# A hybrid encoder layer: attention's projection columns for all tiles ahead of the recurrences, the sample tile first

## The chip, the cores and the metric

The kernel runs on one core of one Trainium2 chip. The metric is the device time of one launch in microseconds (us), the median of several runs. A change of under 0.5% (7 us) cannot be told from none with so few runs.

## What is computed

One layer for two request groups: a prompt of 1024 tokens and a sample of 32 tokens with a cache of 256 past keys. All numbers are float32.

```python
z = x @ w_in                     # (T,1024)@(1024,3252), after a first layer norm
# group A: indexer scores -> top_k of admissible keys -> softmax attention over them
iscore = sum_h wi * relu(qi @ ki.T * D_I**-0.5)      # topk 256 (prompt), 72 (sample)
ya = softmax(where(selected, q @ k.T * HD_A**-0.5)) @ v
# group B: gated linear attention; group C: conv + mLSTM; both carry a state along the tokens
yb, yc = gla(qb, kb, vb, lg), mlstm(conv(cc), vc)
y = concat(ya, yb, yc) @ w_out;  x1 = LN(ALPHA * x + y)
x2 = LN(ALPHA * x1 + MoE(x1))    # router, top 2 of 16 experts inside one group of 4
```

A query sees keys up to the end of its own 64-token chunk, so key counts grow with the tile: 128, 256, ... 1024.

## The kernel before, in words

`trunk` does everything up to the router, `experts` the mixture and the last norm. Each engine has one hand-ordered program, and the engines meet at semaphores.

The tokens are cut into nine tiles `t`: eight of 128 prompt tokens and, last, the sample's 32 (`NPT`, `NT`). A tile goes through strands, generators that exist once per engine with the same slots: `project` (first norm, `w_in` in eight column cuts `CUTS`, turning of q, k and index vectors, indexer scores), `select` (VectorE: 32 rounds of MAX8 and MATCH_REPLACE8 on the scores, L947 and L948, for tiles with over 256 keys), `recur` (groups B and C), `attend` (the four heads in slots 0 to 9, then from slot 10 `w_out`, L1350, residual, second norm) and `route`. `tile_strands` (L338) runs them in passes of `SLOTS_T` = 18 slots: in pass t the engine takes, slot by slot, `attend(t-1)`, `route(t-2)`, `recur(t)`, `project(t+1)` and `select(t)`. So a tile's selection has one pass, the one between its projection and its attention, and the last passes carry the sample alone.

`w_in` is streamed again for every tile, in halves of four of its eight 128-row blocks, through `NWIN` = 3 buffers `win` on the queue of SyncE (SP). Each half is used in one slot (L1249; L1252 for the sample). Two PSUM banks `Z` are taken in turn by the cuts, turns and scores; ScalarE copies them out. `RA` and `RB` serve `recur`; `SC`, `TA`, `MA`, `lm` and `yT` are shared by a tile's heads and its `w_out` part. x after the first norm is stored to `x0_d`, for the residual. Cut 0 of the next tile may only be copied into `zqk` when the last tile's stores of k, v and index keys have landed (`kv_stored`).

```python
for t in range(NT + 2):
    weave([strand(u) for strand, u in ((f_attend, t - 1), (f_route, t - 2), (f_recur, t),
                                       (f_project, t + 1), (f_select, t)) if 0 <= u < NT])
```

Of the kernel before, what the change touches and what calls it, by code (L numbers as in the profile page):

```python
# [22 lines left out]
D = 1024  # L23
# [18 lines left out]
TOKENS = SEQ + SMP  # L42
MORE = -(-(TOKENS - CAP) // 128)
# [13 lines left out]
WCUT = max(b - a for a, b in zip(CUTS, CUTS[1:]))  # L57

# [9 lines left out]

def tokens(t):
    return 128 if t < NPT else SMP  # L70


def keys(t):
    return 128 * (t + 1) if t < NPT else PAST + SMP


def selects(t):

    return keys(t) > (TOPK_P if t < NPT else TOPK_S)
# [44 lines left out]
def build(nc, a, o):  # L124
    ctx = ExitStack()
    with ctx:

        x1_d = nc.dram_tensor("x1_rows", [TOKENS + SPARE, D], F32, kind="Internal").ap()
        acc_d = nc.dram_tensor("sum_rows", [TOKENS + SPARE, D], F32, kind="Internal").ap()
# [30 lines left out]
SLOTS_T = 18  # L160
ORDER = [0, 1, 7, 4, 5, 2, 3, 6]


def weave(strands):
    for _ in range(SLOTS_T):
        for strand in strands:
            next(strand, None)
    for strand in strands:
        assert next(strand, "over") == "over"


CUT_SLOT = [2 * c + 2 for c in range(NCUT)]
LN0_SLOT = 11
CHOOSE_SLOT = 2
PLACE_SLOT = 3
TURN_SLOT = [6, 8]
SCORE_SLOT = [10, 10, 12, 12, 14, 14, 16, 16]
ROUNDS = [0, 1, 1, 2, 2, 3, 2, 3, 2, 3, 2, 2, 4, 2, 2, 1, 0, 0]
NWIN = 3
LOGIT_SLOT = [0, 1, 3, 5]  # L180


def prob_slot(h, v):

    return 2 * h + 1 + v


def bank_uses(t):

    uses = [("x", 0), ("x", 1)]  # L190
    for s in range(1, SLOTS_T):
        if s in CUT_SLOT:
            uses.append(("cut", CUT_SLOT.index(s)))
        if s in TURN_SLOT:
            uses.append(("turn", TURN_SLOT.index(s)))
        uses += [("score", v) for v in range(len(score_units(t))) if SCORE_SLOT[v] == s]
    return uses


def use(t, what, which):  # L200

    return 2 + sum(len(bank_uses(u)) for u in range(t)) + bank_uses(t).index((what, which))


def trunk(nc, a, o, win, ident, ones, chosen_sum, expert, before, token_gate, ps, x1_d, acc_d, slot_d):
    ctx = ExitStack()
    S = semaphores(nc, ctx)
    x0_d = nc.dram_tensor("x0_rows", [TOKENS, D], F32, kind="Internal").ap()
    with ctx:
        def sb(name, shape, dt=F32):  # L210
# [17 lines left out]
        ln0g, ln0b = sb("ln0g", [128, D]), sb("ln0b", [128, D])  # L228
        ln1g, ln1b = sb("ln1g", [128, D]), sb("ln1b", [128, D])
# [9 lines left out]
        xT = sb("xT", [128, KD, 128])  # L239
        zqk = sb("zqk", [128, 2 * WA])  # L240
        zix = sb("zix", [128, 2 * H * DI])
        zw = sb("zw", [128, 2, H])
# [12 lines left out]
        qT = sb("qT", [128, 2, 2, 128])  # L255
        qiT = sb("qiT", [128, 128])
# [25 lines left out]
        qkT = sb("qkT", [128, 4, 128])  # L282
        att = sb("att", [128, H, 128])
# [12 lines left out]
        mi = sb("mi", [128, H, 128])  # L296
        mm = sb("mm", [128, H, 128])
# [8 lines left out]
        RA, RB = ps[1][:, 0:512], ps[1][:, 512:1024]  # L306
        SC = ps[2]
# [4 lines left out]
        cache_loads += [(cach[:, :, WA + DI * h:WA + DI * h + DI], a["cache_kidx"][0, 0].rearrange("(b p) d -> p b d", p=128)) for h in range(H)]  # L312
        vec_loads = [
# [5 lines left out]
            (vc[:], a["cache_v"][0, 0].rearrange("(b p) h d -> p b (h d)", p=128)),  # L319
            (ln1g[:], bc(a["ln1_g"][0])), (ln1b[:], bc(a["ln1_b"][0])),  # L320
# [4 lines left out]
        grp = lambda t: "p" if t < NPT else "s"  # L325
# [12 lines left out]
        def tile_strands(f_attend, f_route, f_recur, f_project, f_select):  # L338

            weave([f_project(0)])  # L340
# [4 lines left out]
        def nothing(t):  # L345
            return iter(())
# [5 lines left out]
        def _(sp):  # L352
            def load_x(t):
                n = tokens(t)
                if t >= 2:
                    sp.wait_ge(S(f"x0_stored{t % 2}"), 16 * (t // 2))
                    sp.wait_ge(S("p_ps"), use(t - 2, "x", 1) + 1)
# [1641 lines left out]
```

## Time and profile before

| | |
|---|---|
| runs | 1384.53, 1388.47, 1391.79 us (median 1388.47) |
| the profiled execution | 1388.47 us; its span from first to last instruction 1376.8 us, 11.7 us lie around it |
| busy in the span | TensorE (PE) 1194.2 us, VectorE (DVE) 726.7, ScalarE (ACT) 408.2, GpSimd (POOL) 406.0 |
| trunk | start to the last `route` matmul at 1062 us |
| experts and last norm | from 1074 us to the end |

A row of a timeline is start, duration, engine, line, operation, output<-inputs, shape and count; the idle time before it and what ended that stand in brackets. A float32 matmul shows as two records, a transpose as one. The granted clock of TensorE is 1.00 at its upper level, 2.4 GHz, and 0.50 at 1.2 GHz; a stage's figure is the mean. Ends of matmuls are modelled, so durations of small ones overlap; differences of starts are used where it matters.

### The profile page before, as it was taken

The page shows a single profiled execution, that of the slowest core. Times are in us where ns is not written, and L with a number is a line of the kernel's source. Part 1 is how long each engine was busy: PE and PEld are TensorE (multiplying, and loading weights), DVE is VectorE, ACT ScalarE, POOL GpSimd, SP SyncE. Part 2 cuts the span into 40 slices and gives each one's busy share as a digit, 9 for nine tenths or more (in the row PEclk, how much of TensorE's full clock was granted, in tenths as well). Part 3 has the DMA queues.
Part 4 walks back from the last instruction along what each step waited for, and adds up shares of the span by engine and source line. Part 5 has one row for each costly group of instructions (what it writes and reads, how often), then busy time and mean ns, then how long its engine had stood idle before and what let it go on. Part 6 is the DMA issues. An engine that isn't in the chain of part 4 may idle for free. (4 is left out here: it accounts for less than half of the span.)

```text
span 1376.8 us, 16707 instructions
## 1 busy us (share of the span) xinstructions
PE 1194.2 (87%) x6141; PEld 798.3 (58%) x6141; DVE 726.7 (53%) x1742; ACT 408.2 (30%) x861; POOL 406.0 (29%) x439
## 2 busy tenths in 40 slices
PE   5899799999999999999999979859973499999960
PEld 2466475565665575575566548535642477877840
DVE  0013323677877879789789979994263000000006
ACT  1142332532531531532432243214211121122116
POOL 7112105315215305404601440121022233233216
PEclk9999899999999999899989966865575699999985
DMA  8975753753543553542535333330001699999935
GB/s 260 319 258 169 294 182 106 235 175 128 191 155 118 194 161 102 176 140 92 165 109 161 107 131 112 115 131 16 16 31 25 143 318 307 314 303 298 295 84 211
DMA packets 151781, 235.63 MB, mean 171 GB/s; under 512 B 22859, under 2 KB 125170, under 8 KB 151570
## 3 DMA queue, kind: packets, MB, share of 16 engines
q1 hardware_dynamic: 139394, 203.09, 45.4%
q0 software_dynamic: 10544, 31.06, 9.1%
q8 instruction: 50, 0.82, 0.2%
q10 hardware_dynamic: 1760, 0.40, 0.1%
q14 instruction: 33, 0.27, 0.1%
HBM read 206.97 MB, written 31.74 MB: 173 GB/s over the span
## 5 line engine op out<-in xcount | busy, mean ns | idle before, releaser
L1249 PE MATMUL bank_pair<-win,xT 128*128 128x384 f32 (+3 forms) x1024 | 394.2, 535 | 15.1 <-DMA win<-in_w_in 14.1
L1249 PEld LDWEIGHTS bank_pair<-win,xT 128*128 128x128 f32 x1024 | 197.6, 201 | 158.2 <-issue 70.4
L947 DVE MAX8 top<-score 128x8 f32<-128x384 f32 (+6 forms) x201 | 175.0, 871 | 4.2
L948 DVE MATCH_REPLACE8 score<-top,score 128x384 f32<-128x384 f32 (+6 forms) x201 | 171.9, 855 | 0.0
L1350 PE MATMUL bank_pair<-w_out,yT 128*128 128x512 f32 x256 | 117.0, 611 | 0.0
L598 POOL TENSOR_TENSOR small<-small,pexp 128x4 f32<-128x4 f32 (+1 forms) x9 | 9.4, 1045 | 321.9 <-DVE small L1137 321.9
L1350 PEld LDWEIGHTS bank_pair<-w_out,yT 128*128 128x128 f32 x256 | 49.2, 195 | 62.4 <-issue 60.7
L1721 DVE TENSOR_TENSOR hT<-gate,bank_pair 128x160 f32<-128x160 f32 x32 | 10.3, 321 | 129.4 <-ACT gate L1679 129.4
L1316 PEld LDWEIGHTS bank_pair<-va,pT 128*128 128x128 f32 (+1 forms) x296 | 47.2, 231 | 29.8 <-ACT pT L655 18.2
L1201 PE MATMUL bank_pair<-ident,lm 128*128 128x128 f32 (+2 forms) x156 | 29.6, 325 | 39.8 <-POOL lm L540 20.1
L1316 PE MATMUL bank_pair<-va,pT 128*128 128x64 f32 (+1 forms) x296 | 51.2, 320 | 12.4 <-ACT pT L655 12.4
L1622 POOL DMA_INDIRECT xg<-x_rows,id_h x32 | 29.3, 915 | 101.6 <-PE bank_pair L1741 94.9
L1757 PE MATMUL bank_pair<-xgT,wg 128*128 128x160 f32 x384 | 57.3, 302 | 0.1
L1757 PEld LDWEIGHTS bank_pair<-xgT,wg 128*128 128x128 f32 x384 | 53.1, 190 | 5.1 <-issue 4.5
L1757 PE MATMUL bank_pair<-xgT,wu 128*128 128x160 f32 x384 | 56.1, 299 | 0.0
L629 POOL TENSOR_SCALAR rel<-rel,zw 128x512 f32<-128x512 f32 (+4 forms) x33 | 45.3, 1372 | 34.1 <-ACT rel L752 32.0
L1757 PEld LDWEIGHTS bank_pair<-xgT,wu 128*128 128x128 f32 x384 | 53.5, 190 | 0.0
L1725 DVE TENSOR_SCALAR rows_b<-bank_pair,w_b 128x256 f32<-128x256 f32 x16 | 7.7, 484 | 86.0 <-PE bank_pair L1774 86.0
L1290 PE MATMUL bank_pair<-kT,qT 64*128 64x512 f32 (+3 forms) x96 | 49.9, 635 | 2.5 <-DVE small L974 2.5
L1201 PEld LDWEIGHTS bank_pair<-ident,lm 128*128 128x128 f32 (+2 forms) x156 | 21.2, 175 | 52.3 <-issue 43.9
L1679 ACT ACTIVATE gate<-bank_pair 128x160 f32<-128x160 f32 x32 | 9.7, 303 | 138.2 <-PE bank_pair L1757 138.2
L561 POOL DMA_INDIRECT slot_tokens<-token_gate,slots_i x18 | 18.4, 1022 | 99.6 <-DVE chosen_sum L1056 77.3
(350 smaller groups left out, 2053.5 us busy)
## 6 DMA issues: line engine op xcount, KB each, us to landing
win<-in_w_in SPq DMA_DIRECT2D x90, 768.0 KB, 4.3
win<-in_w_in SPq DMA_DIRECT2D x18, 1024.0 KB, 5.4
win<-in_w_in SPq DMA_DIRECT2D x18, 840.0 KB, 5.1
win<-in_w_in SPq DMA_DIRECT2D x18, 800.0 KB, 4.3
wg<-in_w_exp_gate SPq DMA_DIRECT2D x12, 1024.0 KB, 17.6
wu<-in_w_exp_up SPq DMA_DIRECT2D x12, 1024.0 KB, 22.8
wd<-in_w_exp_down SPq DMA_DIRECT2D x12, 1024.0 KB, 17.9
x<-in_x_prompt SPq DMA_DIRECT2D x8, 512.0 KB, 6.6
```

Source lines behind the costliest of these rows:

```text
L561: pool.indirect_dma_start(out=slot_d, out_offset=bass.IndirectOffsetOnAxis(ap=slots_i[0:n, t, k:k + 1], axis=0), in_=token_gate[0:n, t, k, ...
L629: ins = G.tensor_scalar(r if h else sc, r, zw[0:n, t % 2, h:h + 1], None, ALU.mult)
L947: step(V.max(top8[0:n], sc))
L948: step(V.match_replace(sc, top8[0:n], sc, NEG))
L1201: tr = lambda out, in_: E.transpose(out, in_, ident[0:in_.shape[0], 0:in_.shape[0]])
L1249: last = mmul(zb[0:n, 0:w], xT[:, kk, 0:n], win[:, i % NWIN, k, 0:w], start=(kk == 0), stop=(kk == KD - 1))
L1290: last = mmul(SC[0:n, c:c + w], qT[b:b + HA, t % 2, h // 2, 0:n], kt[b:b + HA, h // 2, c:c + w], start=True, stop=True)
L1316: last = mmul(MA[0:n, HA * h:HA * h + HA], pT[0:kb, g % 2, b - b0, 0:n], vv[:, HA * h:HA * h + HA], start=(b == 0), stop=(128 * b + kb == K))
L1350: last = mmul(SC[0:n, 512 * c:512 * c + 512], yT[:, k, 0:n], w_out[:, k, 512 * c:512 * c + 512], start=(k == 0), stop=(k == KD - 1))
L1622: pool.indirect_dma_start(out=xg[e % 2][0:HALF, b, :], out_offset=None, in_=x1_d, in_offset=bass.IndirectOffsetOnAxis(ap=id_h[b][:, e, 0:1 ...
L1721: V.tensor_tensor(hT[:, f, :], gate[:, f, :], GU[f][:, CAP:2 * CAP], ALU.mult).then_inc(S("h_ready"), 1)
L1757: last = E.matmul(GU[f][:, CAP * m:CAP * m + CAP], w[:, k, 128 * f:128 * f + 128], xgT[:, e % 2, k, :], start=(k == 0), stop=(k == KD - 1))
```

## The change

The sample becomes tile 0 and prompt tile t-1 becomes tile t. `project` is cut in two. The new strand `pre` does first norm, cuts 0 and 1 (q, k, v, index columns) and the turns for all nine tiles, one tile every three ticks, from a resident copy `wa` of those 932 columns that lies in the later space of `w_out`. `project` keeps the six other cuts; it reads the normed x back from `x0_d` and turns it a second time. `attend` is cut into `heads` and `mix`. Every strand of a tile now starts at its own tick of one table (`STARTS`, a tick is a slot; `pass_at(q)` = 35 + 18 q); `heads` and `select` run ahead of the tile's recurrence, and a selection is spread over `SELECT_TICKS` ticks. Queries of all tiles are kept (`qT`, where the heads' result `ya` then lies too). `zqk` and `zix` share space with `qk` and `qkT`, the second `xT` with `mi` and `mm`, and `ln1` is loaded over `ln0`. The `w_out` load stands behind the sample's `project` on SP's queue.

```diff
-SLOTS_T = 18
-ORDER = [0, 1, 7, 4, 5, 2, 3, 6]
-CUT_SLOT = [2 * c + 2 for c in range(NCUT)]
-SCORE_SLOT = [10, 10, 12, 12, 14, 14, 16, 16]
-ROUNDS = [0, 1, 1, 2, 2, 3, 2, 3, 2, 3, 2, 2, 4, 2, 2, 1, 0, 0]
+PASS = 18
+FIRST_PASS = 35
...
+KINDS = ("heads", "mix", "route", "recur", "pre", "project", "select", "late")
+STARTS = {
+    "heads": [15, 21, 27, 38, 48, pass_at(2), pass_at(4), pass_at(6), pass_at(8)],
+    "mix": [pass_at(t + 1) + 10 for t in range(NT)],
+    "route": [pass_at(t + 2) for t in range(NT)],
+    "recur": [pass_at(t) for t in range(NT)],
+    "pre": [3 * t for t in range(NT)],
+    "project": [28] + [pass_at(t - 1) for t in range(1, NT)],
+    "select": [10, 14, 24, 24, 31, 42, pass_at(2) - 9, pass_at(4) - 8, pass_at(6) - 8],
+    "late": [27, 33, pass_at(8)],
+}
+SELECT_TICKS = [1, 0, 0, 10, 13, 21, 36, 36, 36]
...
+ORDER = [7, 4, 5, 2, 3, 6]
+HALF_SLOT = [1, 2, 3, 4, 5, 6, 7, 8, 10, 11, 15, 16]
...
+        flat = w_out[:].rearrange("p k n -> p (k n)")
+        wa = [flat[:, KD * CUTS[j]:KD * CUTS[j + 1]].rearrange("p (k n) -> p k n", k=KD) for j in range(2)]
...
+            def pre(t):
...
+                    if s == 4:
+                        sp.wait_ge(S("x0_ready"), t + 1)
+                        sp.dma_start(x0_d[row0(t):row0(t) + n], x0[0:n, t % 2, :]).then_inc(S(f"x0_stored{t % 2}"), 16)
+                    if s == 5 and t + 2 < NT:
+                        load_x(t + 2)
...
+                    if s == 8:
+                        sp.wait_ge(S("p_copied"), zuse("pre", t, "cut", 1) + 1)
+                        sp.dma_start(kout[0, 0, r0:r0 + n].rearrange("s h d -> s (h d)"), zqk[0:n, WA:2 * WA]).then_inc(S("kv_stored"), 16)
...
+                if i == 1:
+                    sp.wait_ge(S("p_ps"), zuse("pre", NT - 1, "cut", 1) + 1)
+                    sp.dma_start(w_out[:], a["w_out"][0].rearrange("(k p) n -> p k n", p=128)).then_inc(S("w_out_loaded"), 16)
...
+                for s in range(span):
+                    for _ in range(rounds * (s + 1) // span - rounds * s // span):
                         step(V.max(top8[0:n], sc))
                         step(V.match_replace(sc, top8[0:n], sc, NEG))
```

What it moves shows at three places.

TensorE at the start, from the first tile's turned x on; `lm` holds the cache's keys, `x` the normed tile, `xT` (and `mimm`) its turned form. Before:

```order
1 L1201 MATMUL bank_pair<-ident,lm 128x128 x6
2 L1201 MATMUL bank_pair<-ident,x 128x128 x8
3 L1249 MATMUL bank_pair<-win,xT 128x512 x8
4 L1249 MATMUL bank_pair<-win,xT 128x420 x8
5 L1249 MATMUL bank_pair<-win,xT 128x384 x8
6 L1201 MATMUL bank_pair<-ident,zqk 128x128 x4
```

and with the change, two tiles later in its program:

```order
24 L1353 MATMUL bank_pair<-ident,x 128x128 x8
25 L1388 MATMUL bank_pair<-w_out,mimm 128x420 x8
26 L1463 MATMUL bank_pair<-kiTs,qiT 32x288
27 L1353 MATMUL bank_pair<-ident,qk 128x128 x4
28 L1463 MATMUL bank_pair<-kiTs,qiT 32x288
29 L1388 MATMUL bank_pair<-w_out,xT 128x512 x8
30 L1353 MATMUL bank_pair<-ident,qkT 128x128 x2
```

Tile 2's x (row 24) now stands ahead of tile 1's second cut (row 25), tile 2's first cut (row 29) follows, and the sample's scores (rows 26 and 28) lie between.

VectorE in the last pass that selects over 1024 keys; `mw`, `att`, `qk`, `gS` and `small` belong to the recurrence. Before:

```order
991 L974 TENSOR_SCALAR small<-small 128x1
992 L1102 SCALAR_TENSOR_TENSOR qk<-zg,dec 128x256
993 L1103 TENSOR_TENSOR qk<-zg,dec 128x256
994 L1104 TENSOR_TENSOR gS<-gS_p,ecol 128x192
995 L947 MAX top<-score 128x8
996 L948 MATCH_REPLACE score<-top,score 128x1024
```

with two more such pairs up to the recurrence's next step (row 1001); with the change:

```order
1054 L1086 MAX top<-score 128x8
1055 L1087 MATCH_REPLACE score<-top,score 128x1024
1056 L1254 SCALAR_TENSOR_TENSOR qk<-zg,dec 128x256
1057 L1255 TENSOR_TENSOR qk<-zg,dec 128x256
1058 L1256 TENSOR_TENSOR gS<-gS_p,ecol 128x192
1059 L1086 MAX top<-score 128x8
1060 L1087 MATCH_REPLACE score<-top,score 128x1024
1061 L1260 TENSOR_TENSOR small<-bank_pair,bif 128x8
```

One or two rounds stand between two steps instead of up to three; the 32 rounds of this tile are spread over two passes.

TensorE at the end of the trunk; `wr` is the router, `yT` turned y or x1. Before, the sample's last head, `w_out` and router close it:

```order
732 L1316 MATMUL bank_pair<-vc,pT 32x64 x2
733 L1316 MATMUL bank_pair<-va,pT 32x64
734 L1201 MATMUL bank_pair<-ident,y 128x32 x8
735 L1356 MATMUL bank_pair<-w_out,yT 32x256 x32
736 L1201 MATMUL bank_pair<-ident,lm 128x32 x8
737 L1373 MATMUL bank_pair<-wr,yT 32x16 x8
```

and with the change the last prompt tile's:

```order
768 L1581 MATMUL bank_pair<-wr,yT 128x16 x8
769 L1590 MATMUL bank_pair<-chosen_sum,ones 128x16
770 L1591 MATMUL bank_pair<-small,upper_x 128x16
771 L1353 MATMUL bank_pair<-ident,qT 128x128 x2
772 L1353 MATMUL bank_pair<-ident,y 128x128 x6
773 L1558 MATMUL bank_pair<-w_out,yT 128x512 x16
774 L1353 MATMUL bank_pair<-ident,lm 128x128 x8
```

No heads stand between the second last tile's router (row 768) and the last tile's `w_out` (row 773) any more; its heads moved into the pass before.

## Rows read from the trace of the kernel before

**Rows 1.** Stages: us, busy PE, PEld, DVE, ACT, POOL, clock, DMA share, GB/s

```profile
0.00:76.10 76.10, 52.99 (x148) 28.91 (x149) 3.58 (x10) 11.23 (x24) 28.87 (x65) 0.98 0.92 294
76.10:149.40 73.30, 70.40 (x311) 46.64 (x311) 23.95 (x59) 25.64 (x50) 14.98 (x16) 0.95 0.61 204
149.40:345.60 196.20, 186.63 (x819) 117.16 (x820) 102.72 (x296) 67.97 (x143) 58.49 (x59) 0.98 0.55 186
345.60:558.00 212.40, 208.54 (x891) 128.77 (x890) 172.16 (x431) 73.66 (x153) 71.55 (x75) 0.96 0.49 158
558.00:800.80 242.80, 231.31 (x952) 145.16 (x952) 209.15 (x428) 82.06 (x162) 80.16 (x77) 0.92 0.40 131
800.80:927.80 127.00, 101.99 (x871) 73.14 (x871) 112.47 (x206) 39.35 (x95) 24.52 (x29) 0.70 0.37 120
927.80:1015.50 87.70, 77.22 (x320) 50.73 (x319) 37.25 (x132) 26.52 (x52) 10.31 (x17) 0.60 0.04 13
1015.50:1074.50 59.00, 25.44 (x173) 15.62 (x173) 23.18 (x105) 7.11 (x25) 13.42 (x15) 0.56 0.13 33
1074.50:1376.80 302.30, 239.68 (x1666) 192.13 (x1666) 42.28 (x77) 74.62 (x158) 103.75 (x89) 0.90 0.91 259
```

**Rows 2.** Timeline of TensorE, first and second pass

```profile
54.52 20.91 PE L1249 MATMUL bank_pair<-win,xT 128*128 128x384 f32 x64 [0.38 <-ACT zr L655]
...
76.66 1.04 PE L1201 MATMUL bank_pair<-ident,x 128*128 128x128 f32 x8
...
78.62 9.85 PE L1249 MATMUL bank_pair<-win,xT 128*128 128x512 f32 x24
```

**Rows 3.** Groups of VectorE: count, busy us, mean ns, idle before

```profile
L947 DVE MAX8 top<-score 128x8 f32<-128x384 f32 (+6 forms) x201 | 175.0, 871 | 4.2
L948 DVE MATCH_REPLACE8 score<-top,score 128x384 f32<-128x384 f32 (+6 forms) x201 | 171.9, 855 | 0.0
...
L947 DVE MAX8 top<-score 128x8 f32<-128x1024 f32 x32 | 39.2, 1224 | 0.7
L948 DVE MATCH_REPLACE8 score<-top,score 128x1024 f32<-128x1024 f32 x32 | 38.7, 1208 | 0.0
```

**Rows 4.** GpSimd's L484 (ns min/median/max); DMA issues: count, KB, us to landing

```profile
L484 POOL TENSOR_TENSOR x<-x,ln0g x9: 2342/2347/2353, 8.9 to 759.8; 128x1024 f32<-128x1024 f32 x8, 32x1024 f32<-32x1024 f32 x1
...
win<-in_w_in SPq DMA_DIRECT2D x90, 768.0 KB, 4.3
...
x<-in_x_prompt SPq DMA_DIRECT2D x8, 512.0 KB, 6.6
x_rows<-x SPq DMA_DIRECT2D x8, 512.0 KB, 7.9
w_out<-in_w_out SPq DMA_DIRECT2D x1, 4096.0 KB, 15.4
...
out_k_p<-zqk SPq DMA_DIRECT2D x8, 128.0 KB, 4.5
```

**Rows 5.** Timeline of TensorE, last passes of the trunk

```profile
940.34 3.78 PE L1290 MATMUL bank_pair<-kT,qT 64*128 64x512 f32 x4
944.05 1.97 PE L1316 MATMUL bank_pair<-va,pT 128*128 128x64 f32 x8
945.81 1.06 PE L1201 MATMUL bank_pair<-ident,yT 128*128 128x128 f32 x4
...
991.26 9.19 PE L1350 MATMUL bank_pair<-w_out,yT 128*128 128x512 f32 x16
...
1000.76 7.13 PE L1350 MATMUL bank_pair<-w_out,yT 128*128 128x512 f32 x16
...
1015.56 1.09 PE L1201 MATMUL bank_pair<-ident,lm 128*128 128x128 f32 x4 [4.57 <-POOL lm L540]
...
1029.73 0.59 PE L1383 MATMUL bank_pair<-small,upper_x 128*128 128x16 f32 x2
...
1061.66 0.29 PE L1382 MATMUL bank_pair<-chosen_sum,ones 128*32 128x16 f32 x2 [4.21 <-DVE small L1038]
```

More of the change, by code:

```diff
@@ L200, in use, with half_slots, cut_slots, logit_slot @@
-def use(t, what, which):
-    return 2 + sum(len(bank_uses(u)) for u in range(t)) + bank_uses(t).index((what, which))
+RECUR_SLOTS = 16
+def half_slots(t):
+    return [1 + i // 2 for i in range(2 * NCUT2)] if sample(t) else HALF_SLOT
+def cut_slots(t):
+    return half_slots(t)[1::2]
+def logit_slot(t, h):
+    return h if len(block_groups(t)) == 1 else (0, 1, 3, 5)[h]
+def prob_slot(t, h, v):
+    return h + 1 if len(block_groups(t)) == 1 else 2 * h + 1 + v
+def heads_slots(t):
+    return prob_slot(t, H - 1, len(block_groups(t)) - 1) + 2
@@ new lines, in in_order, with mixes_before, heads_before, residuals_before @@
+def in_order(uses):
+    table = {}
+    for tick in range(TICKS):
+        for at, k, t in strands(KINDS):
+            for what, which in uses(k, t, tick - at):
+                table[k, t, what, which] = len(table)
+    return table
+Z_USE = in_order(z_uses)
+R_USE = in_order(r_uses)
+def mixes_before(t):
+    return sum(at < STARTS["heads"][t] for at in STARTS["mix"])
+def heads_before(t):
+    return sum(at <= STARTS["mix"][t] for at in STARTS["heads"])
+def residuals_before(t):
+    return 0 if t == 0 else QS + 2 * (t - 1)
@@ L883, in recur @@
                     yield
-            tile_strands(attend, route, recur, project, nothing)
+            weave({"heads": heads, "mix": mix, "route": route, "recur": recur, "pre": pre, "project": project, "select": select})
         @block.vector
@@ new lines, in select @@
+                rounds = (TOPK_S if sample(t) else TOPK_P) // 8
+                span, first = SELECT_TICKS[t], len(score_units(t))
+                if t == 1:
+                    dve.wait_ge(S("slots_cleared"), 48)
+                if not selects(t):
+                    step(V.memset(sc, 0.0))
+                    step(V.memset(corner, NEG))
+                    yield
+                    return
+                for _ in range(first):
+                    yield
+                dve.wait_ge(S("rel_used"), units_before(t + 1))
@@ new lines, in columns @@
+            def columns(t, j, zb, xt, w, k0):
+                n, width, qs = tokens(t), CUTS[j + 1] - CUTS[j], quarters(j)
+                for k in range(w.shape[1]):
+                    kk = k0 + k
+                    if not sample(t):
+                        last = mmul(zb[0:n, 0:width], xt[:, kk, 0:n], w[:, k, 0:width], start=(kk == 0), stop=(kk == KD - 1))
+                        continue
+                    for q in range(QS):
+                        last = mmul(zb[SMP * q:SMP * q + SMP, 0:qs[q + 1] - qs[q]], xt[:, kk, 0:n],
+                                    w[:, k, qs[q]:qs[q + 1]], start=(kk == 0), stop=(kk == KD - 1))
+                return last
```

727 lines of the change are left out of this document (402 added, 325 removed).

## The prediction

> **What bounds the kernel now.** I read the stages first [rows 1]. The trunk ends at 1062 us with the sample's last placement matmul [rows 5]; the 302 us after it, experts and last norm, keep their instructions and their order, so I leave them as they are. In the trunk four stages differ. From 0 to 76 us TensorE (PE) is busy 53 us while the DMA engines are at 0.92: the first tile waits for weights. From 149 to 558 PE is busy 395 of 409 us at a clock near 0.97, VectorE (DVE) 275: PE is the bound. From 558 to 928 DVE is busy 322 of 370 us, and PE's clock falls to 0.92 and then 0.70: selection over 640 to 1024 keys has overtaken PE, and PE, waiting for the recurrence's steps that stand behind the rounds, loses its clock as well. From 928 to 1074 nothing is left to fill PE: one full tile's attention and then the sample's pass through a chain at clock 0.60 and 0.56. Selection is 175.0 + 171.9 = 347 us of DVE [rows 3], and until 149 us DVE has only 27.5 us of work [rows 1]. So there is room: DVE's idle start can take work from DVE's full end.
>
> How much room? Busy PE times granted clock, stage by stage to 1074 us, is 51.9 + 66.9 + 182.9 + 200.2 + 212.8 + 71.4 + 46.3 + 14.2 = 847 us [rows 1]. That is PE's work at full clock, an estimate. The change removes none of it and adds the second turning of x, at 1.04 us a tile [rows 2] about 9 us: 856. Loads of `w_in` shrink by the two attention cuts, eight tiles' worth, but DMA does not bind after 76 us (share 0.37 to 0.61), so I cost that at nothing.
>
> **The start, up to the first full projection.** A 384-column cut at full rate is 16 records of 20.91/64 = 5.2 us, the 512-column one 16 of 9.85/24 = 6.6 us, the 420-column one by its width 5.6 us [rows 2]. So `pre` of a prompt tile costs PE 6.6 + 5.6 + 1.0 for x + 0.8 for six transposes = 14 us, with handoffs 15. Its other loop: x ready, store to DRAM 7.9 us, then on the same SP queue the next x's load, then the last tile's k, v and index stores, 4.5 us [rows 4], then ScalarE may copy the next cut 0. With issue times some 14 us; it just hides beside PE's 15. GpSimd's gain and bias, 2 x 2.35 us a tile with or without VectorE's rounds beside it [rows 4], and the cleared constants behind it hide too.
>
> The sample's x is ready at 8.9 + 2 x 2.35 = 13.6 us, as tile 0's was (that row holds the 32-row form at the same duration). Tile 2's x has to wait for the store of the sample's, a load of 6.6 us and its own norm (4.7 on GpSimd, some 4 before it): 13.6 + 7.9 + 6.6 + 8.7 = 37 us, and on PE tile 1's second cut stands behind its turning: that cut ends at 45. Seven more tiles at 15: 150. In between lie the heads of the sample and tiles 1 and 2. A head at 1024 keys takes 3.78 + 2 x (1.97 + 1.06) = 9.8 us at half clock [rows 5], so four take 20 us at full clock, 2.5 per 128 keys: 13 us here. Scores add 6, the sample's six cuts 10: 179. But those six cuts need 12 loads, 9.2 MB at 294 GB/s [rows 1] 31 us, and they start only when SP is past the last tile's x: with some 25 us of PE work beside them, 8 us are lost: 187. Then `w_out`, 15.4 us [rows 4], stands ahead of tile 1's first weights on the queue; with the loads ahead of it I lose 10: **197 us**.
>
> **Eight passes with a projection.** PE's work in them is the 856 less the start's (8 x 14 + 4 for `pre`, 13, 6, 10: 145) less the end's. The end holds one recurrence, the heads of 1024 keys and two mixes. A recurrence: in the second pass 66.9 us less eight cuts and x and turns (6 x 5.25 + 12.2 + 1.8 = 45.5) leaves 21. A mix: `w_out` 2 x 7.1 [rows 5], two turnings of 1.0, router and placement 2: 18. So the end is 21 + 20 + 36 = 77 and the passes hold 634 us.
>
> What is lost on top? Where PE was the bound, with DVE at 81% (172 of 212 us), the stage took 212.4 for 200.2 of work, a factor 1.06; with DVE at 86% it was 242.8 for 212.8, 1.14; at 89%, 127 for 71 [rows 1]. DVE's 684 us before 1074 lose to the start the sample's and tile 3's selection (about 45, by width from the 78 us at 1024 keys and a fixed part [rows 3]), the nine first norms' statistics and three tiles' heads (I put them at 27), and to the end about 50. That leaves some 560 in passes of about 690, 81%. I take 1.07: 634 x 1.07 = 678. The first pass is worse: tile 4's whole selection and the start of tile 5's (53 us, by width again) with the sample's recurrence and two tiles' heads are some 80 us of DVE against 66 of PE; I add 10. So the passes end at 197 + 688 = **885 us**; before, the sample's pass began at 928.
>
> **The end.** The pass from 928 to 1015.5 held the same heads over 1024 keys and the same mix, and the sample's recurrence. Now the recurrence is a full tile's, 21 instead of about 13 us of PE; at the clock 0.60 of that stage 10 to 13 more, part of it hidden: 98. Then the second last tile's router, 14.2 us from x1's turning to placement (1015.56 to 1029.73). Then, with no heads between, the last mix: y's turning 2, `w_out` 16.3, the norm 8 (its last matmul ends at 1007.9, x1's turning starts at 1015.56), the router's 14.2 again: 41 [rows 5]. So 885 + 98 + 14 + 41 = 1038 against 1062: 24 us less. Against the profiled execution's own 1388.5 (span 1376.8 and 11.7 around it; it is the median of the three runs as well) that is 1364.5, say **1365 us**.
>
> **Half clock at the end.** From 928 to 1015.5 PE is busy 77 of 88 us and yet mostly at 1.2 GHz; it comes back to 2.4 GHz only inside `w_out` (9.19, then 7.13 us for the same 16 records) [rows 1, 5]. I therefore price the end at that stage's clock. The Trainium skill, TensorE: Matmul & The Clock Gate, What's actually happening, has it that the default state is throttled and that activity releases the throttle; by that an engine busy for nine tenths should run at full clock, and the end would be some 25 us shorter. The row says otherwise, so the sum goes by the row.
>
> **Rivals.**
> *Both bounds give way.* If the passes lose only 3% (DVE's work spread one round a slot) and the fuller recurrence keeps PE's clock up at the end, 25 and about 25 us go: 1315, or 1340 with one of them. For it: 149 to 558 lost 6 to 7% with far more uneven rounds. Against: a pass now has 12 half cuts in 18 slots where it had 16, and slots 9, 12 to 14 and 17 have none to cover the recurrence's handoffs.
> *No change.* The passes lose 10.5%, between the factors 1.06 and 1.14: +22, 1387. DVE's 81% decides; it is near the share at which the loss grew.
> *Slower, in the start.* The store and load loop exceeds PE's 15 us: x's store, the next load and the k, v stores follow each other on SP, and PE's next x stands behind them. Each us over 13 for the two landings (7.9 + 4.5 now) costs 8; at a period of 20 us it is +40: 1405. For it: `wa`, small vectors and the cache land at the same time. Against: after 30 us the queue carries only 1.3 MB a tile.
> *Slower, in the passes.* The recurrence's chain with fewer matmuls as cover sets the pass: at factor 1.15, +50: 1415. Against: the pass from 76 to 149 had a recurrence and one projection alone and took 73 us for 67 of work [rows 1].
> That the change does not do what it says is ruled out by the order shown.
>
> **How the numbers follow.** Forecast (1350 to 1380) 0.42; both bounds give way 0.18; no change 0.16; slower in the start 0.13; slower in the passes 0.11. The range 1325 to 1410 leaves out the lower half of the second case and about half of the last two. Within 0.5% (1381.5 to 1395.4, about what a measurement here can tell) is the third: 0.16. Faster 0.60, slower 0.24.
>
> **What would show it.** Right: the sample's recurrence starts near 190 us, the last prompt tile's near 885; between them PE is busy over 90% at a clock over 0.93 and DVE about 80%; after it about 150 us at half clock; selection of tile 3 runs beside `pre`. Wrong: x's turnings over 17 us apart in the start, gaps on PE before the recurrence's steps in the second half of each pass, DVE over 87% in any pass but the first, or a clock near 1.00 after the last projection.

## The result and the profile after

The changed kernel takes 1452.75 us (median of 4 runs, 1452.0 to 1454.44), the kernel before 1390.13 (4 runs, 1384.53 to 1394.25): a ratio of 1.0486, 95% interval 1.0441 to 1.053. It is 63 us slower where I had forecast 24 us faster.

I count passes from 0; a pass goes from one recurrence's first step, the turning of `zc`, to the next one's. Pass 0 holds the sample's recurrence, passes 1 to 7 those of the first seven prompt tiles, each with the next tile's projection; then come the last tile's recurrence and the end. The stages of the changed kernel, columns as in [rows 1]; the first row is the start, eight passes follow, then the last recurrence, the rest of the trunk, and the experts:

```profile
0.00:201.70 201.70, 170.88 (x1029) 94.06 (x1030) 61.64 (x187) 63.09 (x195) 88.97 (x113) 0.94 0.48 154
201.70:315.60 113.90, 88.93 (x387) 51.75 (x388) 83.28 (x215) 32.50 (x73) 24.20 (x28) 0.78 0.42 136
315.60:398.10 82.50, 74.65 (x390) 47.21 (x389) 66.27 (x138) 27.59 (x53) 26.79 (x28) 0.88 0.40 123
398.10:502.00 103.90, 91.64 (x413) 61.85 (x412) 69.11 (x171) 31.85 (x62) 17.68 (x24) 0.89 0.36 114
502.00:599.20 97.20, 91.44 (x360) 55.80 (x361) 64.96 (x152) 29.95 (x54) 30.78 (x32) 0.88 0.38 120
599.20:696.80 97.60, 91.62 (x426) 62.24 (x425) 63.31 (x155) 32.71 (x62) 18.11 (x23) 0.92 0.39 120
696.80:796.80 100.00, 93.17 (x361) 57.30 (x361) 70.75 (x154) 30.47 (x54) 32.79 (x33) 0.88 0.37 117
796.80:896.90 100.10, 95.01 (x437) 64.19 (x438) 67.77 (x154) 33.30 (x62) 18.26 (x22) 0.91 0.37 117
896.90:988.80 91.90, 81.16 (x344) 52.99 (x345) 71.03 (x151) 25.96 (x46) 15.29 (x20) 0.89 0.40 126
988.80:1085.00 96.20, 80.59 (x320) 58.97 (x320) 38.06 (x113) 29.65 (x52) 12.18 (x16) 0.66 0.05 15
1085.00:1136.20 51.20, 31.27 (x96) 20.28 (x96) 17.20 (x77) 5.19 (x9) 12.39 (x14) 0.63 0.22 60
1136.20:1451.20 315.00, 239.95 (x1668) 192.39 (x1667) 43.35 (x85) 74.63 (x158) 106.38 (x91) 0.88 0.87 248
```

The kernel before has the same stages: start to 76.1 us, eight passes to 927.8, the end of the trunk at 1062 [rows 1, 5].

| stage | before | after | difference |
|---|---|---|---|
| start | 76.1 | 201.7 | +125.6 |
| eight passes | 851.7 | 787.1 | -64.6 |
| last recurrence to last placement | 134.2 | 147.4 | +13.2 |
| experts and last norm | 314.8 | 315.0 | +0.2 |
| span | 1376.8 | 1451.2 | +74.4 |

The span of before needs care. I took it for that of the execution of 1388.47 us, with 11.7 us around it. In the 26 executions of that kernel beside the runs below, 1378.35 to 1403.73 us, the time is only 1.65 to 1.85 us longer than the span, so the profile is most likely of one of about 1378.5 us. In another profile, that of the filled run below (1402 us, the same program up to there), the eight passes take 873.8 us. With 62.6 us between the median times and the other rows as they are, the passes of the change gain about 76 us (an estimate) and not 65.

The start and the end came near the forecast, 197 and 153 us. The passes were to take 688 us and took 787. Busy PE times granted clock, pass by pass, gives 622 us of PE work in them (an estimate; clocks are given to two digits, so a sum over the passes is good to some 5 us), and I had put 634 there; VectorE is busy 556 us, and I had put 560. So the work was sized rightly, and what a pass adds to it was not: 787 / 622 = 1.265, where I took 1.07 and 10 us.

What TensorE waited for in the eight passes, in total, times, and longest:

```profile
PE bank_pair L1484 <- DVE small L1115: 18.5, 3, 8.7
PE bank_pair L1590 <- DVE small L1186: 17.4, 5, 8.2
PE bank_pair L1388 <- ACT rel L894: 14.7, 5, 5.5
PE bank_pair L1353 <- DMA x<-x_rows: 9.7, 1, 9.7
PE bank_pair L1353 <- DVE lm L1145: 8.5, 4, 2.3
PE bank_pair L1512 <- ACT pT L783: 5.7, 6, 2.4
```

The heads' next logits wait for the maximum of the last (L1115), the placement's count for the choice of experts (L1186), the half cuts for a bank that the scores hold (L894), and once x waits behind the 4 MB of `w_out` on SP's queue. One of the five waits that make up the 17.4 us shows how such a wait comes about. TensorE in pass 7:

```profile
899.78 0.68 PE L1618 MATMUL bank_pair<-a2b,glrT 17*128 17x192 f32 x2
...
900.87 5.33 PE L1388 MATMUL bank_pair<-win,xT 128*128 128x384 f32 x16
914.43 0.61 PE L1590 MATMUL bank_pair<-chosen_sum,ones 128*128 128x16 f32 x2 [8.24 <-DVE small L1186]
```

and VectorE in the same time:

```profile
895.66 1.22 DVE L1086 MAX8 top<-score 128x8 f32<-128x1024 f32 x1
...
902.16 1.21 DVE L1087 MATCH_REPLACE8 score<-top,score 128x1024 f32<-128x1024 f32 x1
903.40 0.36 DVE L1221 TENSOR_SCALAR gtmp<-bank_pair 128x192 f32<-128x192 f32 x1
...
907.68 1.23 DVE L1086 MAX8 top<-score 128x8 f32<-128x1024 f32 x1
...
910.26 0.17 DVE L1162 TENSOR_SCALAR small<-small 128x16 f32<-128x16 f32 x1
...
914.20 0.17 DVE L1186 TENSOR_TENSOR small<-small 128x16 f32<-128x16 f32 x1
```

Three rounds end at 903.4, the recurrence's step, whose input PE finished at 900.5, comes only then, a fourth round follows, and the choice of experts, some twenty short steps in 4 us, starts at 910.3. All that time the next half cut stands behind the count in TensorE's order; it starts at 915.31, right behind the placement, and its row shows no wait of its own.

### The profile page after: what moved, and what is told of

It reads as the page before. It is cut to its first block and busy times, and to the rows that moved or that the text cites. A ratio compares the mean times of both kernels' runs of the same rounds, so it can differ in the third digit from the quotient of the medians.

```text
span 1451.2 us, 16893 instructions
## 1 busy us (share of the span) xinstructions
PE 1230.3 (85%) x6213; PEld 819.0 (56%) x6213; DVE 716.7 (49%) x1743; ACT 416.9 (29%) x879; POOL 403.8 (28%) x440
## 5 line engine op out<-in xcount | busy, mean ns | idle before, releaser
L1388 PE MATMUL bank_pair<-win,xT 128*128 128x384 f32 (+1 forms) x768 | 312.2, 559 | 14.7 <-ACT rel L894 14.7
L1388 PEld LDWEIGHTS bank_pair<-win,xT 128*128 128x128 f32 x768 | 160.2, 218 | 121.9 <-issue 39.8
L1484 PE MATMUL bank_pair<-kT,qT 64*128 64x512 f32 (+3 forms) x96 | 52.0, 658 | 23.1 <-DVE small L1115 23.1
L1512 PE MATMUL bank_pair<-va,pT 128*128 128x64 f32 (+1 forms) x296 | 48.2, 306 | 7.8 <-ACT pT L783 7.8
L1388 PE MATMUL bank_pair<-w_out,mimm 128*128 128x512 f32 (+1 forms) x128 | 54.0, 577 | 0.9 <-ACT kiTs L783 0.9
L593 POOL TENSOR_TENSOR small<-small,pexp 128x1 f32<-128x1 f32 (+1 forms) x18 | 10.1, 562 | 155.9 <-DVE small L1053 155.7
L1353 PE MATMUL bank_pair<-ident,x 128*128 128x128 f32 (+1 forms) x144 | 26.0, 339 | 30.6 <-POOL x L739 20.3
L1388 PE MATMUL bank_pair<-w_out,xT 128*128 128x512 f32 (+1 forms) x128 | 51.6, 556 | 0.0
L935 ACT ACTIVATE lm<-lm,small 128x1024 f32<-128x1024 f32 (+1 forms) x9 | 11.2, 1242 | 137.1 <-POOL small L594 137.1
## 6 DMA issues: line engine op xcount, KB each, us to landing
w_out<-in_w_out SPq DMA_DIRECT2D x1, 4096.0 KB, 15.5
```

What stands on the lines that cost most here:

```text
L1353: tr = lambda out, in_: E.transpose(out, in_, ident[0:in_.shape[0], 0:in_.shape[0]])
L1388: last = mmul(zb[0:n, 0:width], xt[:, kk, 0:n], w[:, k, 0:width], start=(kk == 0), stop=(kk == KD - 1))
L1484: last = mmul(SC[0:n, c:c + w], qT[b:b + HA, t, h // 2, 0:n], kt[b:b + HA, h // 2, c:c + w], start=True, stop=True)
L1512: last = mmul(MA[0:n, HA * h:HA * h + HA], pT[0:kb, g % 2, b - b0, 0:n], vv[:, HA * h:HA * h + HA], start=(b == 0), stop=(128 * b + kb == K))
```

## The experiments

Theories: **A**, VectorE's rounds stand ahead of the small steps that PE waits for; **B**, the recurrence's chain over five engines, with what stands ahead of its steps on PE, sets the pass, and the products of the projection are only its cover (work that PE does while it would wait anyway); **C**, the `w_out` load in pass 0. The rule of the prediction, a pass is PE's work times a factor, is the rival of B. For each run one row over its eight passes is what I read; columns as in [rows 1]. In the changed kernel that is 787.1 us with 707.6 busy at 0.88. The runs with both cuts, with short cuts in the kernel before, with short heads, and of the kernel before without rounds were executed once.

**Selection left out** (2 rounds of 32 stay):

```diff
-                rounds = (TOPK_S if sample(t) else TOPK_P) // 8
+                rounds = 2
```

> The changed kernel with two selection rounds for each selecting tile in place of 32 (the sample's too): 30 of 32 rounds of the selection are left out, so VectorE loses some 320 us of work and PE none. In the changed kernel the eight passes with a projection take 787 us: 625 of PE work at full clock, 80 idle, 82 lost at half clock. Theory A (VectorE's rounds stand ahead of the small operations that PE waits for): idle falls to about 25 us, the half-clock loss with it to about 35, the passes to about 690 and the time to 1350 to 1370. Theory B (PE loses to its own thin cover: handoffs of the recurrence and the clock, wherever the rounds are): the passes stay above 755 and the time above 1420. Theory C (the load of w_out ahead of tile 1's x, in the first pass alone): only the first pass shortens, by what the heads there wait for, some 15 us; the time is 1435.

Measured 1376.35 us (8 runs, 1364.83 to 1384.96), ratio to before 0.9938 (0.9898 to 0.9978):

```profile
193.10:912.90 719.80, 683.66 (x3105) 439.00 (x3105) 269.65 (x818) 244.06 (x466) 193.84 (x207) 0.91 0.42 130
```

and what PE still waits for in these passes:

```profile
PE bank_pair L1388 <- ACT rel L894: 11.7, 5, 3.7
PE bank_pair L1353 <- DMA x<-x_rows: 9.2, 1, 9.2
PE bank_pair L1590 <- DVE small L1186: 4.0, 3, 1.7
...
PE bank_pair L1484 <- DVE small L1115: 2.2, 2, 1.8
```

PE's two long waits for VectorE fall from 35.9 to 6.2 us and the passes by 67 (PE idles 43 us less and is busy 24 us less, at a higher clock). A holds for that much, though VectorE was busy only 71% of the time; but 720 us for 622 of work is still a factor 1.16.

**Half of the projection's products left out** (loads stay; its routing is not the reference's, so only the passes are read):

```diff
...
-                for k in range(w.shape[1]):
+                for k in ks:
...
-                        last = columns(t, ORDER[c], zb, xt, win[:, i % NWIN], 4 * (half % 2))
+                        last = columns(t, ORDER[c], zb, xt, win[:, i % NWIN], 4 * (half % 2), (0, 3))
```

> The changed kernel with two of the four products of each half cut of the six full cuts left out (the loads stay): PE loses about 21 of the 42 us that a pass spends in them, 165 us over the eight passes. Theory A and any in which PE's work sets the pass: the passes shorten by 130 to 165 us, to 620 to 655, the time to 1290 to 1320. Theory B (the recurrence's chain and its handoffs set the pass, and the products are only cover): the passes shorten by less than 60 us, clock and busy share fall instead, and the time stays above 1390.

```profile
196.90:957.10 760.20, 639.10 (x2722) 411.12 (x2721) 560.35 (x1290) 242.22 (x466) 184.10 (x208) 0.78 0.40 126
```

PE's work falls from 622 to 498 us, the passes by 27. So the products are mostly cover, as B has it: nearly all of what is left out turns into idle and half-clock time. The rule of the prediction is refuted here.

**Both at once:**

> The two cuts of the runs before at once: two selection rounds in place of 32, and two of four products left out of each half cut (so the outputs' routing is not the reference's, and only the time up to the last recurrence is read). With the rounds gone alone the eight passes took 720 us, with the products gone alone 760 (787 before). PE's work in them is then about 500 us. Theory B (the recurrence's chain, then the mix's norm at the pass's end, set the pass): the passes stay at 650 to 700, near what the rounds alone gave, with PE idle and at half clock for 150 us and more. Rival (PE's work and VectorE's rounds bound in turn, and each hid the other's gain): they fall to 560 to 600.

```profile
189.30:902.00 712.70, 631.95 (x2722) 408.55 (x2721) 273.47 (x820) 242.49 (x466) 193.56 (x207) 0.79 0.42 134
```

713 against 720 with the products in: without rounds, half of the products is worth 7 us of eight passes, too little for the rival of B. (B's own range, 650 to 700, was missed as well.) What PE waits for now is, for the most part, not the recurrence:

```profile
PE bank_pair L1590 <- DVE small L1186: 19.2, 3, 6.4
PE bank_pair L1353 <- POOL lm L653: 13.9, 4, 3.5
...
PE bank_pair L1710 <- DVE yb L1293: 3.6, 4, 0.9
```

The first is the choice of experts, the second the norm behind `w_out`; the recurrence's own steps (`yb`, and three shorter ones) make 8 of 81 us of idle time. So which links of a pass's chain set its length, the recurrence's or those of the mix and the router beside it, is not shown.

**More products** (the first two, or all four, products of each first half cut are computed a second time, each as a product by itself, before the half cut's own; the hunk that lets `columns` do so is left out, and the diff shows the first of the two runs):

```diff
...
+                        if half % 2 == 0:
+                            columns(t, ORDER[c], zb, xt, win[:, i % NWIN], 0, range(2), True)
                         last = columns(t, ORDER[c], zb, xt, win[:, i % NWIN], 4 * (half % 2))
```

> The changed kernel with 12 of the 48 products of each pass's full cuts computed a second time (the first two of each first half cut; the first result is overwritten), some 10.5 us more PE work a pass and 80 us over the eight passes, about what the change moved out of them. If PE's work sets the pass, the passes grow by 80 us and the time to about 1535. Theory B (handoffs set the pass, and what PE does meanwhile only holds its clock): idle and half-clock loss shrink by nearly as much as the work grows, the passes change by -15 to +20 us, and the time is 1440 to 1475.

> The same with 24 of the 48 products twice: 21 us more PE work a pass, 165 us in all, so that a pass holds about 100 us of work, as in the middle passes of the kernel before. If PE's work sets the pass: 165 us more, time 1615. Theory B: half of it or more is absorbed in idle and half-clock time, and then PE is the bound, as it was before the change: passes of 102 to 108 us, 830 to 865 in all, time 1495 to 1530.

Measured 1490.61 and 1533.78 us; the passes:

```profile
200.30:1021.60 821.30, 759.47 (x3297) 484.40 (x3297) 552.67 (x1279) 245.34 (x466) 183.23 (x207) 0.89 0.35 114
```

```profile
200.40:1064.80 864.40, 807.63 (x3488) 512.55 (x3489) 555.64 (x1288) 245.26 (x466) 183.37 (x207) 0.92 0.33 108
```

53 us more work give 34, 120 give 77: 0.64 us for each us added, against 0.22 for each that the half-products run took away. Cheap, not free; the first of the two is above what B allowed, and the second's time is just above. Pass by pass the second run holds 743 us of PE work, as much as the kernel before (734 by its stages), and its passes take 864 us against 852 to 874 there: with the same work and the rounds spread out, the passes are no shorter than they were.

**The same question to the kernel before** (six of eight products of both attention cuts left out, in every tile):

```diff
-                        for k in range(4):
+                        for k in range(4) if ORDER[c] > 1 else ((0,), (3,))[half % 2]:
```

> The kernel before with six of the eight products of the two attention cuts left out in every tile (their outputs and the attention are not the reference's; the time up to the sample's recurrence is read). PE loses about 9 us of work a pass, most of what the change moves out of the passes. From the first recurrence to the sample's the kernel before takes 852 us for eight passes, the six between 160 and 811 us 651 for 596 of work. My own prediction's rule (a pass is PE's work times 1.07): those six shorten by 50 to 60 us. Theory B (the chain is right below PE's work and takes over): they shorten by less than 30.

```profile
73.50:960.70 887.20, 798.20 (x3573) 521.92 (x3573) 618.64 (x1419) 289.25 (x602) 251.07 (x254) 0.82 0.46 149
```

and the kernel before, in its own profile and in that of the filled run below:

```profile
76.10:927.80 851.70, 798.88 (x3837) 510.87 (x3837) 620.45 (x1419) 288.68 (x602) 249.69 (x254) 0.91 0.47 155
```

```profile
77.00:950.80 873.80, 820.51 (x3840) 524.41 (x3840) 621.70 (x1423) 289.71 (x603) 251.23 (x254) 0.89 0.46 151
```

By the row of this run PE's work is 655 us, 727 in the kernel before by the same sum, and the passes take 887 us, not less than the 852 of before; the six named passes take 679 instead of 651. The granted clock is 0.82 for 0.91. That it is longer I don't read from one profile, as unchanged passes took 852 and 874. Shorter by 50 it is not. So in the kernel before, too, those products were cover.

**The kernel before without rounds** (two rounds, as in the first run):

> The kernel before with two selection rounds for 32 in each selecting tile (the rest of the selection left out). If the change gains in the passes only where the rounds had bound the kernel before (its passes of 117, 126 and 127 us), then without rounds the kernel before keeps its first five passes (73, 100, 97, 106, 107) and runs the last three in about 105, 108 and 90: 785 in all, time about 1310, and the change, at 1376 without rounds, is then further behind than with them: 66 us against 63 or more. Rival: the passes of the kernel before stay above 830; then not the rounds but PE's work set them.

```profile
76.00:869.40 793.40, 775.91 (x3836) 498.95 (x3836) 297.43 (x880) 289.76 (x602) 256.64 (x254) 0.94 0.50 163
```

1320.75 us, the passes 793 where I had expected 785 (75, 102, 95, 99, 103, 107, 110, 103; the last was to take 90). By median times, with this kernel run once, the rounds cost the kernel before 63 to 69 us and the changed one 76. If the change gained by relief of the selection, it would have to be further behind without rounds than with them; by times it is 56 us behind without and 63 with, which in runs that lie up to 20 us apart is no difference I can tell. So no relief is to be seen: spread over all passes the rounds cost about as much as crowded into the last three. And without rounds the factor is 1.08 in the passes of the kernel before (793 us for 733 of work, pass by pass) and 1.16 in those of the change: it grows as the passes get thinner.

**The `w_out` load in eight pieces**, behind tile 1's x:

```diff
-    "late": [27, 33, pass_at(8)],
+    "late": [27, 38, pass_at(8)],
...
-                    sp.dma_start(w_out[:], a["w_out"][0].rearrange("(k p) n -> p k n", p=128)).then_inc(S("w_out_loaded"), 16)
+                    for k in range(KD):
+                        sp.dma_start(w_out[:, k], a["w_out"][0, 128 * k:128 * k + 128]).then_inc(S("w_out_loaded"), 16)
...
```

> The changed kernel with the 4 MB load of w_out cut into eight loads of 0.5 MB, two steps apart, and all of them behind tile 1's x on the queue. Theory C: the 9.7 us in which PE waits for x in the first pass go, and some 5 us of half clock behind them: that pass 114 to about 99, the time 1437. Rival: tile 1's weights then wait for the pieces, or the heads' reductions in the first pass wait as long as before; the first two passes keep their 196 us within 4 and the time is 1448 to 1456.

1446.96 us (two runs, 1443.63 and 1450.29), the passes 785.9, pass 0 111.2 us instead of 113.9. What PE waits for in pass 0:

```profile
PE bank_pair L1488 <- DVE small L1119: 15.5, 2, 13.1
PE bank_pair L1392 <- ACT rel L898: 2.3, 1, 2.3
```

The 9.7 us for x are gone, and the heads' wait for VectorE (these are L1484 and L1115 of the changed kernel) has grown from 11.3 us in that pass to 15.5. C explains little: 3 us of pass 0, which in the filled run below, the same program as the change up to there, took 119.3 us, and at most 6 us of the time.

**Half cuts spread over the pass:**

```diff
-HALF_SLOT = [1, 2, 3, 4, 5, 6, 7, 8, 10, 11, 15, 16]
+HALF_SLOT = [1, 2, 4, 5, 7, 8, 9, 10, 12, 13, 15, 16]
```

> The changed kernel with the half cuts spread over the pass (slots 1, 2, 4, 5, 7, 8, 9, 10, 12, 13, 15, 16 in place of 1 to 8, 10, 11, 15, 16). Theory B in the form that the cover stands in the wrong slots: idle and half clock of the steady passes fall from some 17 us to about 12 each, 30 to 40 us in all, the time 1412 to 1425. Theory A: the waits for VectorE stay, the passes change by less than 10 us and the time is 1442 to 1462.

1481.37 us, 29 more than the change, and neither theory's number; the passes take 808.0. In pass 3 the second half of `w_out`'s products now starts 73.3 us after the pass's start instead of 69.8, as a half cut of 2.75 us stands ahead of it, the recurrence's last products start at 80.3 instead of 76.8, and the pass ends 2.9 us later. There cover in a slot without a wait is in the chain's way. The last pass, which has no half cuts, is 8 us longer as well; why, no run shows.

**The mix earlier**, in the odd passes alone, then in all but the last with the router behind it and the heads of tiles 5 to 7 in the second half of their passes:

```diff
-    "mix": [pass_at(t + 1) + 10 for t in range(NT)],
+    "mix": [pass_at(t + 1) + (10 if t % 2 else 4) for t in range(NT)],
```

> The changed kernel with the mix six slots earlier in the odd passes, those without heads (its w_out products in slots 6 and 7 in place of 12 and 13, the turning of x1 in slot 11 in place of 17). Theory B, in the form that the norm between w_out and the turning of x1 (16 to 18 us from the last w_out product to the turning, with 7 us of half cuts as cover) ends the pass: passes 1, 3, 5 and 7 shorten by 6 to 10 us each, the even ones by nothing; the time falls to 1415 to 1430. Rival: the recurrence's steps alone set the pass and w_out's products were their cover, so that the odd passes shorten by less than 2 us or grow; the time is 1446 to 1470.

```diff
-    "heads": [15, 21, 27, 38, 48, pass_at(2), pass_at(4), pass_at(6), pass_at(8)],
-    "mix": [pass_at(t + 1) + 10 for t in range(NT)],
-    "route": [pass_at(t + 2) for t in range(NT)],
+    "heads": [15, 21, 27, 38, 48, pass_at(2) + 10, pass_at(4) + 10, pass_at(6) + 10, pass_at(8)],
+    "mix": [pass_at(t + 1) + (10 if t == NT - 2 else 2) for t in range(NT)],
+    "route": [pass_at(t + 2) - (0 if t == NT - 2 else 8) for t in range(NT)],
...
-CHOOSE_SLOT = 2
-PLACE_SLOT = 3
+CHOOSE_SLOT = 4
+PLACE_SLOT = 11
```

> The changed kernel with the mix in slots 2 to 9 of every pass but the last, the router's products right behind it and the choice of experts in the pass's second half (the placement stays in slot 3 of the next pass), and the heads of tiles 5 to 7 in slots 10 to 19. So neither the norm behind w_out nor the choice of experts nor the wait for the selection stands at a pass's end or beginning. Theory B: the six steady passes fall from 98 to 86 to 90 us each, the eight to 700 to 730, and the time to 1365 to 1395. Rival (VectorE's rounds delay the recurrence's steps wherever the rest stands): the passes stay above 760 and the time above 1425.

Both lose: 1463.51 and 1480.03 us, passes of 800.6 and 807.2. In pass 3 of the first run `w_out`'s two halves (7.0 us each) stand ahead of the attention products of the recurrence: those start at 50.5 us instead of 36.1. Of the second run passes 3 to 6:

```profile
516.60:611.10 94.50, 90.05 (x360) 55.84 (x358) 57.59 (x137) 28.70 (x53) 25.80 (x27) 0.87 0.40 129
611.10:722.50 111.40, 98.94 (x423) 64.64 (x424) 75.96 (x169) 33.57 (x63) 24.21 (x28) 0.86 0.32 100
722.50:812.50 90.00, 85.32 (x362) 53.45 (x360) 59.63 (x137) 29.01 (x53) 25.57 (x27) 0.92 0.43 136
812.50:926.40 113.90, 100.23 (x434) 65.18 (x434) 83.55 (x172) 34.47 (x63) 26.45 (x28) 0.88 0.31 98
```

The passes without heads take 90 and 94 us, those with heads 111 and 114, at 9 to 15 us more PE busy. The heads' own waits add to the pass: in passes 4 and 6 PE waits 7.6 and 6.2 us for turned probabilities (`pT`), in passes 3 and 5 not at all.

**The heads shortened** to 128 keys in every prompt tile, with the rounds whole, with two rounds, and with half of the products and six of eight of `w_out`'s left out as well (of the first edit one place of three):

```diff
...
-                n, K = tokens(t), keys(t)
+                n, K = tokens(t), head_keys(t)
...
```

> The changed kernel with every prompt tile's heads over the first 128 keys only (the logits, turns and values over the further keys, up to 1024, are left out; the selection stays whole). PE loses 8 to 20 us of work in each of the passes 2, 4 and 6 and some in pass 0. Theory B1 (the heads stand on PE ahead of the recurrence's first steps, so an even pass is the heads and then the chain): passes 2, 4 and 6 shorten by 10 to 15 us each, the eight from 787 to 740 to 755, time 1390 to 1415 with the end's heads gone too. Rival B2 (the recurrence's chain with the rounds sets every pass, the heads run in its gaps): the even passes shorten by less than 5 us each, and the eight stay above 770.

> The same with two selection rounds for 32. The rounds alone gave passes of 89 to 95 us (even and odd alike), 720 in all. B1: passes 2, 4 and 6 fall to 76 to 82 and the odd ones stay, 680 to 695 in all. B2: all stay near 90, over 705.

> The same, and two of four products of each half cut and six of eight of w_out left out, so that a prompt pass keeps some 45 us of PE work (its routing is not the reference's; only the time up to the last recurrence is read). If what remains is the recurrence's own chain over five engines, this shows its length beside two turnings, a mix and a choice of experts: I expect 65 to 75 us a pass, 540 to 600 in all. Rival: over 640, then the chain is 80 us long by itself and no order of PE's work could have given the 86 us a pass that the prediction asked for with heads and projection on top.

```profile
198.00:940.00 742.00, 649.98 (x2840) 414.93 (x2840) 543.34 (x1280) 225.99 (x454) 184.37 (x207) 0.88 0.39 127
```

```profile
188.40:876.40 688.00, 641.93 (x2839) 410.76 (x2839) 259.16 (x817) 225.42 (x454) 193.76 (x206) 0.90 0.41 135
```

```profile
188.50:779.00 590.50, 500.42 (x2311) 331.87 (x2311) 263.00 (x819) 223.21 (x454) 194.56 (x208) 0.79 0.49 160
```

All three sums are where I expected them, the single passes not. The heads are worth 45 us, 51 of PE work (622.7 less 572.0); 13 of the 45 lie in pass 0, 24 in passes 2, 4 and 6, which shorten by 11, 6 and 6 and not by 10 to 15 each. Without rounds they are worth 32, and passes 2, 4 and 6 are 82, 84 and 91 us long, not 76 to 82. And with 395 us of PE work in eight passes, a pass is still 74 us.

The step from the second row to the third, 182 us of PE work, is worth 98 us, over half of it. In pass 4 the stretch from `w_out`'s first product to the recurrence's last products takes 14.6 us in the second run (582.27 to 596.89) and 6.0 in the third (540.28 to 546.28), 8.6 of the 11.8 us by which that pass shortens. So `w_out`'s products, unlike the projection's, seem to stand in the pass's chain; no run leaves them out alone.

**The last pass filled**: 36 products that nobody reads, into the free projection bank, two a slot, in the changed kernel's last recurrence, and in the same way in the sample's pass of the kernel before:

```diff
...
+            def fill(_):
+                pe.wait_ge(S("p_copied"), len(Z_USE))
+                for s in range(PASS):
+                    for _ in range(2):
+                        mmul(Z[0], ident[:], w_out[:, 0, 0:512], start=True, stop=True)
+                    yield
...
```

> The changed kernel with 36 products more in the last prompt tile's pass (988.8 to 1085 us), which has no projection: identity times a slice of w_out into the free projection bank, two in each of 18 slots, never read; 16 us of PE work at full clock. If the handoffs of that pass and the clock that falls in them set its time: the clock of that stretch rises from near 0.6 to over 0.8, its 96 us become 82 to 92 and the time 1438 to 1448. Rival: PE stays at half clock and the products stand ahead of the recurrence's steps: 16 to 32 us more, 1468 to 1484.

> The kernel before with the same 36 products in the sample's pass (927.8 to 1015.5 us, clock 0.60). If the clock that falls in the handoffs sets its time: 88 us become 75 to 84 and the time 1372 to 1380, the fastest of all so far. Rival: the products stand ahead of the recurrence's steps at half clock: 1395 to 1415.

1448.21 us in the changed kernel; its last recurrence and what follows it in the trunk:

```profile
992.30:1084.00 91.70, 88.80 (x389) 54.52 (x390) 39.22 (x114) 29.19 (x52) 13.31 (x17) 0.93 0.05 16
1084.00:1132.80 48.80, 30.00 (x101) 18.44 (x99) 16.00 (x75) 5.08 (x9) 11.27 (x13) 0.71 0.20 63
```

The clock rises from 0.66 to 0.93, and the 96.2 us become 91.7, with 29 us more PE work in them (busy times clock; not the 16 that I had expected the products to be). In the kernel before nothing is gained: 1382.67 against 1383.73 us, ratio 0.9984 (0.9943 to 1.0024); in the one profile of that run the sample's pass has clock 0.91 for 0.60 and takes 88 us as before. So in these two passes half-clock time is mostly time in which PE waits anyway. Of the kernels that leave nothing out none is faster than the kernel before by more than its measurement can tell.

## Why the prediction was wrong

- **The start, 197 us: near**, 201.7, in part by luck: PE's work in it was 161 us (170.88 x 0.94), where my terms gave 145, and what was lost on top 41 instead of 52. The store and load loop that might have exceeded PE's 15 us did not set it: by the profile's DMA issues x's store landed in 2.9 us and its load in 3.5, where I had 7.9 and 6.6 [rows 4]. The turnings of x did come 18 us apart on average (25.33 to 152.69 us for the eight prompt tiles), over the 17 that I had named as a sign of being wrong; but from 42.2 to 152.7 us PE was busy 105.7 of 110.5 us, as heads and scores lie between the tiles. But `w_out` ahead of tile 1's x cost its 9.7 us in pass 0, where I had put 10 into the start.
- **PE's work in the passes, 634, and VectorE's, 560: right**, 622 and 556.
- **The factor 1.07: wrong, and this is the step that failed.** I took it from a stage in which each pass held about 100 us of PE work [rows 1], and applied it to passes of 79. Over all eight passes of the kernel before the factor was 852 / 734 = 1.16; I let it fall to 688 / 634 = 1.085, and it rose to 1.265. It is no property of VectorE's share, which came out lower than I had put it, 71% (556 of 787 us) for 81%. A pass does not shrink in step with PE's work: with 395 us of work left in the eight passes they still take 590. From there to 787 it is, in the order of these runs, 98 us for half of the products and six of eight of `w_out`'s, 32 for the heads (45 with the rounds whole) and 67 for the rounds. The projection's products mostly fill time that is there anyway; take 14 us a pass of such cover out and the factor grows.
- **The rounds.** My reason for the gain was that VectorE's idle start takes work from its full end. It did: 62 us of VectorE's work lie in the start now. Yet the rounds cost about as much as before, 76 us of median time and 63 to 69. I judged VectorE by its busy share; the waits of the run without rounds and the rows of pass 7 say that what counts is what stands behind a round in its order.
- **Pass 0: +10 expected, 113.9 us measured** against 73.3 of the first pass before. Without rounds it is 98.6, with short heads 100.6, with both 84.5.
- **The end, 153 us: near**, 147.4, at clock 0.66 and 0.63. The Trainium skill (TensorE: Matmul & The Clock Gate, What's actually happening) has it that the default state is throttled and activity releases it. The filled run agrees with the rule: 0.93 with the products in. But the 25 us that I had put on it were too much: the end went from 147.4 to 140.5.
- **The rivals.** The one with 0.11, a chain with fewer matmuls as cover, is nearest to what happened; its price, factor 1.15 and +50, is near the run without rounds (1.16), and the rounds came on top. I gave it little because one pass had taken 73 us for 67 of work [rows 1]; that pass had neither heads nor mix nor selection.

That moving 112 us of PE work (734 less 622, by stages) out of the passes gave 65 to 87 us, and not the 27 that 124 us of products gave, fits the runs with added products: 120 us less work than in the second of them is worth 77. So a us of work was worth over half a us down to the change's amount and little below it. What stays open is why the short cuts in the kernel before, 72 us less work, then gave nothing, in one execution at clock 0.82; the sample's recurrence and heads moved too, and no run separates that. And which links of the chain set the length of a pass stays open.

## What to carry to other kernels

Before moving work out of a loop to shorten it, remove it there without computing it elsewhere: here that test gave nothing in the kernel before (72 us of PE work) and 27 us in the changed one (124 us), and the place it was moved to charged 126 us. An engine that is 90% busy is not shown to be the bound; a us of its work is worth what its place in the order makes it, from 0.06 (products without rounds) to 0.9 (heads) in these runs. Long pieces of work on an engine that also does a chain's short steps cost by their position, so spreading them thin over every pass can cost as much as crowding them into a few.

## What the runs showed of the hardware

- The granted clock falls where work is taken away: 0.88, 0.78 with half of the products, 0.79 with half and no rounds, 0.79 in the run with the least PE work; in the kernel before 0.91 and, with short cuts, 0.82. So PE stays busy by the record while its work falls: 708 us for 622 of work, and 639 for 498.
- Raising the clock by products that nobody reads from 0.66 to 0.93 shortened a stretch of 96 us by 4.5. There half speed was mostly a symptom of waiting, not its cause.
